# Decay exponents of an SSD scan from one matmul instead of five, with the masked product made on GpSimd

## The chip, the cores and the metric

The kernel runs on all 8 cores of one Trainium2 chip. Each core computes one prompt sequence and 16 of the 128 sample rows, with the same program and no exchange between cores. The metric is device time in microseconds (us) of the slowest core. Engines are called PE (matmul), DVE (vector), ACT (scalar function), POOL (GpSimd) and SP (which issues DMAs); each runs its own instruction stream in order and waits on semaphores.

## The reference, cut to what matters

One decoder layer with three token mixers (gated convolution, Mamba-2 SSD scan, attention over a memory), a gated merge and a SwiGLU. The change concerns the prompt's scan in chunks of 128 tokens, for 32 heads of 64 in 4 groups:

```python
xdt = xs * dt[..., None]
acum = cumsum(dt * a, axis=chunk)
seg = acum[i] - acum[j]
lmat = exp(where(j <= i, seg, -inf))
y_diag[i] = sum_j (C_i . B_j) * lmat[i, j] * xdt[j]
```

For each chunk and head there is a 128x128 matrix of decays: exp of the sum of dt*a over the tokens after j up to i, and zero above the diagonal.

## The kernel before, in words

The 2048 tokens are worked in four tiles of 512 (`t` = 0 to 3). Each tile has an input stage (steps xb, cv, xT: projection, width-4 convolution as four matmuls with diagonal weights `dg` on the shifted copy `xb`, transposes), a scan stage with other projections filled in, a merge and a SwiGLU. Weights come through three slots `WR`; in the first tile they are loaded from f32 by DMAs that POOL issues, and later mostly from a bf16 copy by DMAs that SP issues. The work of the 16 sample rows is spread through the tiles.

All engines walk through one list, `ORDER`, and each does its own part of every step. For the scan stage `scan_order` writes this list: 75 slots `h`, in each of which the scan's own steps stand in a fixed lag, followed by filler steps (z, q, A1 to A4, gate, proj, attention) until PE's planned work, counted in units per step, has reached h+1 of 75 parts. A scan has 16 pairs `p` of group and chunk (four groups, four chunks), and each pair two halves of four heads, so 32 half steps `u`. A slot is some 2.5 us, and a pair takes four slots. Steps of the scan, with the engine that does the work:

- CB (one per group): PE makes C.B of the group's four chunks, 128x512; ACT copies it to `CBs`, which lies in the tile MCt.
- SA(u): PE fills a PSUM bank with the exponents of four heads. A matmul of the identity with a mask (-30000 above the diagonal) writes the bank, and four matmuls of 128 columns add, for each head, the cumulative sum over i, with the broadcast column of `dtab` (dt*a) as weights and the triangle `tri_b` as the moving operand. ACT then takes four exponentials with a bias of its own for each head, `nbi` = ln dt - acum[j], into `Lt`. So dt of the source token is inside the exponent.
- MT(u): DVE multiplies `Lt` with `CBs` to `MT`, in the tile MCt. S1(u), three slots later: PE multiplies it with the tokens `xs_v`, in a bank of its own.
- prep(p), decay(p), Dx (in step YO): POOL multiplies x with the decay to the chunk's end (`xdd`, line 1979), the state `Sf` with the chunk's decay (line 1989), and x with D (line 2008). YO: PE applies and updates the state. SU, S2a, S2b, S2c on DVE and Sc on ACT follow; S3, ynb, S4, S5 normalize and transpose the result, and in S3 POOL takes a power (line 1997) after a sum over a square on ACT.
- Step dt2, in the input stage: DVE finishes dt, and ACT takes ln dt for `nbi`, before the first Silu of the convolution.

In the fourth tile the step s_yn 2 is in the filler between the four z steps and q: a power of 64 columns on POOL for the sample rows (line 2055).

## Time and profile before

| | |
|---|---|
| runs of the kernel, median (lowest to highest) | 2019.64 us (2017.71 to 2020.85) |
| profiled execution, span of the slowest core | 2015.5 us |
| spans of the 8 cores | 1989.5 to 2015.5 us |
| PE, DVE, ACT, POOL busy | 1845.1, 980.9, 904.9, 431.5 us |
| chain that ended last | PE 70%, DMA 14%, issue 5%, DVE 5%, ACT 4% |

The profile is of one execution on the slowest core, core 0. Of that execution no time is recorded beside its span. Times of matmuls overlap one another, since they are pipelined: the distance between starts says what one takes of PE, the duration does not. An idle time in a row names in brackets what ended it. PEld is the loading of weights, which can run beside a matmul.

### The profile page before, as it was taken

What the parts mean: (1) busy time and instruction counts of PE and PEld (TensorE: products, weight loads), DVE (VectorE), ACT (ScalarE), POOL (GpSimd) and SP (SyncE); (2) the same over time, 40 slices, a digit from 0 to 9 for tenths busy, and PEclk for the clock granted to TensorE, in tenths of its full rate; (3) what the DMA queues carried; (4) which work ended last, traced back from release to release, by engine and by line L of the source; (5) the groups of instructions that cost most, each with busy time, mean ns of one, the idle gap of its engine ahead of it and who ended that gap; (6) DMA issues with size and microseconds to landing.
All of it is one profiled execution on the core that took longest, in us unless ns stands there. A gap on an engine that the chain in (4) does not pass through costs nothing.

```text
span 2015.5 us, 36995 instructions; the slowest of 8 cores (1989.5 to 2015.5 us)
## 1 busy us (share of the span) xinstructions
PE 1845.1 (92%) x12040; PEld 934.0 (46%) x12258; DVE 980.9 (49%) x2204; ACT 904.9 (45%) x2046; POOL 431.5 (21%) x570
## 2 busy tenths in 40 slices
PE   4899989879899999988999999988999999999997
PEld 2544544344344554434444454434444445554553
DVE  4447786132134787433425488723434468742212
ACT  4455664023155665312517576512435567631311
POOL 0013442000001434103310243302321053310000
PEclk9999999999999999998999999999999999999999
DMA  8697779999979787987975455587985323256553
GB/s 199 123 186 152 139 137 187 191 226 191 188 200 211 184 186 171 242 202 194 262 206 190 118 143 141 147 220 180 250 225 193 140 100 111 106 158 148 156 123 101
DMA packets 63178, 348.97 MB, mean 173 GB/s; under 512 B 7136, under 2 KB 8800, under 8 KB 36864
## 3 DMA queue, kind: packets, MB, share of 16 engines
q0 software_dynamic: 27968, 161.30, 44.3%
q1 hardware_dynamic: 35024, 185.29, 26.7%
q8 instruction: 105, 1.72, 0.3%
q14 instruction: 81, 0.66, 0.1%
HBM read 405.18 MB, written 69.56 MB: 236 GB/s over the span
## 4 chain that ended last, share of the span: by engine, by line
PE 70%; DMA 14%; issue 5%; DVE 5%; ACT 4%; DVEq 0%; ACTq 0%; POOL 0%; SPq 0%; POOLq 0%
PE ps L750 34%; DMA WR<-wpk 9%; PE ps L1048 6%; PE ps L980 5%; PE ps L842 4%; PE ps L824 3%; PE ps L997 3%; DMA wsc<-WR 2%; DMA WR<-wsc 2%; PE ps L755 1%; PE ps L1009 1%; PE ps L869 1%; PE ps L867 1%; PE ps L920 1%; PE ps L834 1%
## 5 line engine op out<-in xcount | busy, mean ns | idle before, releaser
L750 PE MATMUL ps<-G,WR 128*128 128x512 bf16 (+1 forms) x4038 | 914.4, 374 | 64.2 <-DMA WR<-wpk 41.3
L750 PEld LDWEIGHTS ps<-G,WR 128*128 128x128 bf16 x4160 | 397.5, 99 | 469.1 <-issue 88.0
L1944 POOL DMA_DIRECT2D WR<-wpk x115 | 63.8, 554 | 861.4 <-PE ps L755 241.3
L1533 DVE SCALAR_TENSOR_TENSOR sA<-sA,ps 128x512 f32<-128x512 f32 x96 | 66.0, 687 | 242.8 <-PE ps L997 151.7
L1527 DVE TENSOR_TENSOR HB<-sA,ps 128x512 bf16<-128x512 f32 x88 | 60.3, 688 | 235.9 <-PE ps L750 173.8
L1333 ACT ACTIVATE Ltt<-ps,nbi 128x128 bf16<-128x128 f32 x512 | 146.6, 375 | 53.9 <-PE ps L869 53.4
L1048 PE MATMUL ps<-WR,HB 128*128 128x512 bf16 x688 | 156.1, 385 | 5.5 <-DMA WR<-wpk 4.5
L1442 ACT ACTIVATE sA<-ps 128x512 f32<-128x512 f32 x88 | 52.2, 597 | 169.0 <-PE ps L750 168.9
L980 PE MATMUL ps<-G,WR 128*128 128x512 bf16 x502 | 119.2, 379 | 5.6 <-DVE G L1767 4.6
L842 PE MATMUL ps<-WR,G 128*128 128x512 bf16 x495 | 116.0, 381 | 4.3 <-DVE PTt L1527 3.3
L997 PE MATMUL ps<-YN,WR 128*128 128x512 bf16 x502 | 117.7, 385 | 0.5
L1048 PEld LDWEIGHTS ps<-WR,HB 128*128 128x128 bf16 x704 | 68.7, 99 | 90.5 <-issue 12.6
L824 PE MATMUL ps<-xb,dg 128*128 128x512 bf16 x368 | 97.0, 381 | 2.9 <-DVE dg L1530 1.3
L1208 ACT ACTIVATE G<-ps 128x512 bf16<-128x512 f32 (+2 forms) x73 | 51.7, 728 | 104.4 <-PE ps L777 74.8
L1979 POOL TENSOR_TENSOR xddt<-HB,dsd 128x512 bf16<-128x512 bf16 x64 | 67.5, 1055 | 82.2 <-DVE Btok L1639 73.6
L1428 ACT ACTIVATE sA<-ps 128x512 f32<-128x512 f32 x64 | 38.2, 597 | 103.4 <-PE ps L750 77.3
L1208 ACT ACTIVATE xb<-ps 128x512 bf16<-128x512 f32 x96 | 57.7, 601 | 60.0 <-PE ps L750 59.7
L1527 DVE TENSOR_TENSOR X<-X,ps 128x512 f32<-128x512 f32 x32 | 21.9, 686 | 126.8 <-PE ps L1048 126.8
L1629 DVE COPY histB<-xb 128x3 bf16<-128x3 bf16 x96 | 19.8, 206 | 130.4 <-ACT xb L1208 128.8
L1435 ACT ACTIVATE sA<-ps 128x512 f32<-128x512 f32 x32 | 19.1, 596 | 140.1 <-PE ps L750 140.1
L1995 POOL TENSOR_TENSOR gst<-gst,eps 128x1 f32<-128x1 f32 x64 | 13.4, 209 | 315.1 <-ACT ynbt L1347 315.1
L997 PEld LDWEIGHTS ps<-YN,WR 128*128 128x128 bf16 x512 | 50.9, 99 | 63.5 <-issue 5.4
(258 smaller groups left out, 2807.1 us busy)
## 6 DMA issues: line engine op xcount, KB each, us to landing
WR<-wpk POOLq DMA_DIRECT2D x73, 1024.0 KB, 11.9
WR<-wsc SPq DMA_DIRECT2D x71, 1024.0 KB, 6.1
wsc<-WR SPq DMA_DIRECT2D x27, 1024.0 KB, 10.1
WR<-wpk POOLq DMA_DIRECT2D x32, 768.0 KB, 9.2
WR<-wsc SPq DMA_DIRECT2D x32, 768.0 KB, 5.2
G<-st_ssmT POOLq DMA_DIRECT2D x12, 1024.0 KB, 12.8
sssmT<-G POOLq DMA_DIRECT2D x12, 1024.0 KB, 9.2
wsc<-WR SPq DMA_DIRECT2D x12, 768.0 KB, 7.8
```

What stands on the lines that cost most here:

```text
L750: ins = pe.eng.matmul(bank[:, t0:t0 + cn], w3[:, k, c0:c0 + 128], G1[:, k, t0:t0 + cn], start=k == 0, stop=k == 7)
L824: ins = pe.eng.matmul(bank[:, :], dg[n % 2][:, k, :], xb[n % 2][:, k:k + T], start=k == 0, stop=k == 3)
L842: ins = pe.eng.matmul(bank[:, :], G1[:, k, j * 128:(j + 1) * 128], w3[:, k, :], start=k == 0, stop=k == 7)
L980: ins = pe.eng.matmul(bank[:, :], w3[:, k, :], src[:, k, :], start=k == 0, stop=k == 7)
L997: ins = pe.eng.matmul(bank[:, :], w3[:, k, :], YN[:, k, :], start=k == 0, stop=k == 15)
L1048: ins = pe.eng.matmul(banks[j][:, :], hT_v[:, k0 + k, j * 128:(j + 1) * 128], w3[:, k, :], start=k0 + k == 0, stop=k0 + k == 21)
L1208: return act.eng.activation(out=out, in_=in_, func=AF.Copy, scale=scale)
L1333: ins = act.eng.activation(out=Lt[n % 3][:, hh, :], in_=BANK[step][:, hh * 128:(hh + 1) * 128], func=AF.Exp, bias=nbi[:, h0 + hh:h0 + hh + 1])
L1527: return dve.eng.tensor_tensor(out=out, in0=in0, in1=in1, op=op)
L1533: return dve.eng.scalar_tensor_tensor(out=out, in0=in0, scalar=scalar, in1=in1, op0=op0, op1=op1)
L1944: eng.dma_start(out=WR[i % NSLOT][:, 0:n], in_=src).then_inc(loaded(i)[0], 16)
L1979: eng.tensor_tensor(out=xdd[n % 2].rearrange(h8, h=8), in0=xs_v[:, j, g * 512:(g + 1) * 512].rearrange(h8, h=8), in1=fap(dsd4[:, j, g * 8: ...
```

## The change

SA becomes one matmul. POOL makes, for each half step, a product R of 512 columns: the triangle (j <= i) times dt*a of each of four heads, row by row. PE multiplies the constant `later_b` (1 where j > i) with R, which gives for each head the sum of dt*a over the tokens after j up to i, and zero above the diagonal. ACT takes one exponential of 512 columns without a bias. The mask moves into the eviction of CB, which becomes a product with `tri_b` on DVE instead of a copy on ACT. dt no longer stands in the exponent: POOL makes a second product xd, x times dt, into `xt`, and S1 reads that. ln dt, `dtc` and `nbi` go. R uses the two buffers of `dg` and xt those of `xb`, so a tile's input stage waits for the scan before it. The planned weight of SA falls from 18 to 8 units.

```diff
@@ scan_order: slots and PE weights of the steps
-            o.append((("SA", h // 2), 18))
+            o.append((("SA", h // 2), 8))
+        if h % 2 == 0 and h // 2 + 1 < 2 * NP:
+            o.append((("R", h // 2 + 1), 0))
+        if h % 4 == 2 and h // 4 < NP:
+            o.append((("xd", h // 4), 0))
...
-    out, done, at = [("CB", 0)], 0, 0
+    out, done, at = [("R", 0), ("CB", 0)], 0, 0
@@ tiles
+    R = [dg[i][:].rearrange("p k c -> p (k c)") for i in range(2)]
+    xt = [xb[i][:, 0:512] for i in range(2)]
...
-    dtc = dtn
-    nbi = sb("nbi", [128, 128])
-    lndt = nbi
+    lndt = sb("lndt", [128, 128])
...
-    mneg_b = cstb[:, 2, :]
+    later_b = cstb[:, 2, :]
@@ pe_program
             elif kind == "SA":
...
-                pe.wait_ge(S("dtab"), t + 1)
                 bank = take(RS, step, (S("Lt"), n + 1))
-                pe.eng.matmul(bank[:, :], ident_b, fap(mneg_b, [[0, 4], [1, 128]]), start=True, stop=False)
-                for hh in range(4):
-                    ins = pe.eng.matmul(bank[:, hh * 128:(hh + 1) * 128], fap(dtab[:, j, h0 + hh:h0 + hh + 1], [[0, 128]]), tri_b, start=False, stop=hh == 3)
-                ins.then_inc(S("L_mm"), 1)
+                pe.wait_ge(S("R"), n + 1)
+                pe.eng.matmul(bank[:, :], later_b, R[n % 2], start=True, stop=True).then_inc(S("L_mm"), 1)
             elif kind == "S1":
...
+                pe.wait_ge(S("xd"), t * 16 + p + 1)
                 pe.wait_ge(S("MT"), n + 1)
                 for hh in range(4):
-                    h, hl = g * 8 + half * 4 + hh, half * 4 + hh
-                    ins = pe.eng.matmul(bank[:, hl * 64:(hl + 1) * 64], MT[n % 3][:, hh, :], xs_v[:, j, h * 64:(h + 1) * 64], start=True, stop=True)
+                    cols = slice((half * 4 + hh) * 64, (half * 4 + hh + 1) * 64)
+                    ins = pe.eng.matmul(bank[:, cols], MT[n % 3][:, hh, :], xt[p % 2][:, cols], start=True, stop=True)
@@ act_program
-            elif kind == "dt2":
-                t = step[1]
-                act.wait_ge(S("dt_v"), t + 1)
-                act.eng.activation(out=lndt[:], in_=dtc[:], func=AF.Ln).then_inc(S("lndt"), 1)
...
+                act.wait_ge(S("BY_mm"), t * 32)
                 copy(xb[n % 2][:, 3:3 + T], bank[:, :]).then_inc(S("xb_cp"), 1)
...
-            elif kind == "CB":
-                _, t, g = step
-                act.wait_ge(S("CB_mm"), t * 4 + g + 1)
-                act.wait_ge(S("MT"), t * 32 + (g - 1) * 8)
-                copy(CBs[g % 2].rearrange("p g i -> p (g i)"), BANK[step][:, :]).then_inc(S("CB_ev"), 1)
             elif kind == "SA":
...
                 act.wait_ge(S("MT"), n - 2)
-                act.wait_ge(S("nb"), t + 1)
-                h0 = u // 2 % 4 * 32 + u // 8 * 8 + u % 2 * 4
-                for hh in range(4):
-                    ins = act.eng.activation(out=Lt[n % 3][:, hh, :], in_=BANK[step][:, hh * 128:(hh + 1) * 128], func=AF.Exp, bias=nbi[:, h0 + hh:h0 + hh + 1])
-                ins.then_inc(S("Lt"), 1)
+                act.eng.activation(out=Lt[n % 3].rearrange("p h i -> p (h i)"), in_=BANK[step][:, :], func=AF.Exp).then_inc(S("Lt"), 1)
@@ dve_program
-                ts(dtc[:], dtt[:], 1e-18, ALU.max).then_inc(S("dt_v"), 1)
...
+                dve.wait_ge(S("BY_mm"), t * 32)
+                dve.wait_ge(S("L_mm"), t * 32)
                 dve.eng.tensor_copy(b[:, 0:3], histB[:, c, :])
...
-                dve.wait_ge(S("lndt"), t + 1)
-                tt(nbi[:], lndt[:], acs[:, 0:128], ALU.subtract).then_inc(S("nb"), 1)
...
+            elif kind == "CB":
+                _, t, g = step
+                dve.wait_ge(S("CB_mm"), t * 4 + g + 1)
+                dve.wait_ge(S("MT"), t * 32 + (g - 1) * 8)
+                tt(CBs[g % 2], BANK[step][:, :].rearrange("p (j i) -> p j i", j=4), fap(tri_b, [[0, 4], [1, 128]]), ALU.mult).then_inc(S("CB_ev"), 1)
@@ pool_program
+            if kind == "R":
+                _, t, u = step
+                n = t * 32 + u
+                p, half = u // 2, u % 2
+                pool.wait_ge(S("dtab"), t + 1)
+                pool.wait_ge(S("cv_mm"), (t + 1) * 24)
+                pool.wait_ge(S("L_mm"), n - 1)
+                h0 = p // 4 * 8 + half * 4
+                eng.tensor_tensor(out=R[n % 2].rearrange("p (h i) -> p h i", h=4), in0=fap(tri_b, [[0, 4], [1, 128]]),
+                                  in1=fap(dtab[:, p % 4, h0:h0 + 1], [[1, 4], [0, 128]]), op=ALU.mult).then_inc(S("R"), 1)
+            elif kind == "xd":
+                _, t, p = step
+                n = t * 16 + p
+                g, j = divmod(p, 4)
...
+                pool.wait_ge(S("BY_mm"), 2 * (n - 1))
+                eng.tensor_tensor(out=xt[n % 2].rearrange(h8, h=8), in0=xs_v[:, j, g * 512:(g + 1) * 512].rearrange(h8, h=8),
+                                  in1=fap(dtt[:, j * 32 + g * 8:j * 32 + g * 8 + 1], [[1, 8], [0, 64]]), op=ALU.mult).then_inc(S("xd"), 1)
@@ _consts
-    c[:, 2, :] = np.where(i < j, -30000.0, 0.0).astype(np.float32)
+    c[:, 2, :] = (j > i).astype(np.float32)
```

## Rows read from the trace of the kernel before

**Rows 1.** Page, part 1: busy us, share of the span, instructions.

```profile
PE 1845.1 (92%) x12040; PEld 934.0 (46%) x12258; DVE 980.9 (49%) x2204; ACT 904.9 (45%) x2046; POOL 431.5 (21%) x570
```

**Rows 2.** Stretches of the span: busy us and instructions by engine, clock, DMA share.

```profile
142.00:165.00 23.00, 18.69 (x159) 10.14 (x160) 19.49 (x32) 12.08 (x26) 5.82 (x7) 0.98 0.72 120
346.00:600.00 254.00, 217.30 (x1072) 102.01 (x1090) 65.93 (x141) 72.75 (x122) 14.84 (x28) 0.95 0.93 200
642.00:840.00 198.00, 188.67 (x1369) 99.15 (x1396) 141.25 (x262) 120.70 (x342) 74.94 (x102) 0.99 0.82 191
```

**Rows 3.** Timeline of PE in the second scan: start us, us, instruction.

```profile
701.85 0.38 PE L867 MATMUL ps<-cstb 128*128 128x512 bf16 x1
702.06 0.39 PE L869 MATMUL ps<-cstb,dtab 128*128 128x128 bf16 x4
702.28 0.39 PE L950 MATMUL ps<-cstb,sCt 128*128 128x128 bf16 x4
```

**Rows 4.** Groups of instructions by line: busy us, mean ns, idle before.

```profile
L1333 ACT ACTIVATE Ltt<-ps,nbi 128x128 bf16<-128x128 f32 x512 | 146.6, 375 | 53.9 <-PE ps L869 53.4 <-DVE MCt L1527 0.3
...
L1527 DVE TENSOR_TENSOR MCt<-Ltt,MCt 128x512 bf16<-128x512 bf16 x128 | 74.3, 581 | 8.0 <-ACT Ltt L1333 7.8
...
L1979 POOL TENSOR_TENSOR xddt<-HB,dsd 128x512 bf16<-128x512 bf16 x64 | 67.5, 1055 | 82.2 <-DVE Btok L1639 73.6 <-PE ps L895 8.1
...
L1527 DVE TENSOR_TENSOR HB<-sA,ps 128x512 bf16<-128x512 f32 x88 | 60.3, 688 | 235.9 <-PE ps L750 173.8 <-ACT sA L1442 62.0
...
L869 PE MATMUL ps<-cstb,dtab 128*128 128x128 bf16 x512 | 49.9, 220 | 0.0
```

**Rows 5.** Timeline of all engines, fourth scan, 1656 to 1662.5 us.

```profile
1656.75 0.55 POOL L1997 TENSOR_TENSOR gst<-gst,mhalf 128x1 f32<-128x1 f32 x1
...
1657.02 0.60 ACT L1313 ACTIVATE sA<-ps 128x512 f32<-128x512 f32 x1 [0.74 <-PE ps L842]
...
1661.92 0.38 PE L867 MATMUL ps<-cstb 128*128 128x512 bf16 x1
```

**Rows 6.** Timeline of all engines, third tile, 1060 to 1063 us.

```profile
1060.14 0.31 ACT L1275 ACTIVATE nbi<-dtn 128x128 f32<-128x128 f32 x1 [1.75 <-DVE dtn L1530]
...
1062.60 0.38 PE L834 MATMUL ps<-cstb,sCt 128*128 128x128 bf16 x4 [0.96 <-ACT sCt L1296]
```

**Rows 7.** Timeline of all engines, fourth scan, 1614 to 1631.5 us.

```profile
1615.06 10.61 POOL L2055 TENSOR_TENSOR YN<-YN,mhalf 128x64 f32<-128x64 f32 x1
...
1622.99 0.38 PE L867 MATMUL ps<-cstb 128*128 128x512 bf16 x1
...
1623.43 5.34 PE L750 MATMUL ps<-G,WR 128*128 128x512 bf16 x24
1625.65 1.03 POOL L1979 TENSOR_TENSOR xddt<-HB,dsd 128x512 bf16<-128x512 bf16 x1
...
1626.65 1.22 POOL L1989 TENSOR_TENSOR Sf<-Sf,eac 128x512 f32<-128x512 f32 x1
...
1630.22 0.38 PE L892 MATMUL ps<-Sbf,CT 128*128 128x512 bf16 x1 [1.44 <-ACT Sbf L1208]
```

**Rows 8.** Timeline of PE after the first scan, at a wait for weights.

```profile
415.17 9.53 PE L1009 MATMUL ps<-WR,HB 128*128 128x512 bf16 x32 [5.40 <-DMA WR<-wpk]
```

**Rows 9.** Stretches behind two waits of PE, columns as in rows 2.

```profile
416.00:425.00 9.00, 9.00 (x39) 3.91 (x39) 3.46 (x5) 3.09 (x6) 0.00 (x0) 0.77 1.03 236
...
1628.00:1634.00 6.00, 4.11 (x20) 1.69 (x20) 5.83 (x9) 4.16 (x12) 4.55 (x4) 0.83 0.53 176
```

**Rows 10.** Tile MCt: min/median/max ns of one, first and last start.

```profile
L1527 DVE TENSOR_TENSOR MCt<-Ltt,MCt x128: 405/418/3756, 149.3 to 1774.7; 128x512 bf16<-128x512 bf16 x128
```

**Rows 11.** Timeline of all engines, third scan, 1206.5 to 1213.5 us.

```profile
1207.42 0.78 POOL L1952 DMA_DIRECT2D X<-cache_v  x1
...
1207.81 3.76 DVE L1527 TENSOR_TENSOR MCt<-Ltt,MCt 128x512 bf16<-128x512 bf16 x1
...
1213.05 0.38 PE L950 MATMUL ps<-cstb,sCt 128*128 128x128 bf16 x4 [1.82 <-DVE sCt L1530]
```

More of the change, by code:

```diff
@@ L862, in pe_program @@
                 n = t * 32 + u
-                p, half = u // 2, u % 2
-                j, h0 = p % 4, p // 4 * 8 + half * 4
-                pe.wait_ge(S("dtab"), t + 1)
                 bank = take(RS, step, (S("Lt"), n + 1))
-                pe.eng.matmul(bank[:, :], ident_b, fap(mneg_b, [[0, 4], [1, 128]]), start=True, stop=False)
-                for hh in range(4):
-                    ins = pe.eng.matmul(bank[:, hh * 128:(hh + 1) * 128], fap(dtab[:, j, h0 + hh:h0 + hh + 1], [[0, 128]]), tri_b, start=False, stop=hh == 3)
-                ins.then_inc(S("L_mm"), 1)
+                pe.wait_ge(S("R"), n + 1)
+                pe.eng.matmul(bank[:, :], later_b, R[n % 2], start=True, stop=True).then_inc(S("L_mm"), 1)
             elif kind == "S1":
@@ L1970, in pool_program @@
                     cast_load(i)
-            if kind == "prep":
+            if kind == "R":
[12 more added lines that the diff above has]
+                g, j = divmod(p, 4)
+                pool.wait_ge(S("xT_a"), (t + 1) * 10)
+                pool.wait_ge(S("xT_d"), (t + 1) * 10)
+                pool.wait_ge(S("hst"), (t + 1) * 24)
+                pool.wait_ge(S("BY_mm"), 2 * (n - 1))
+                eng.tensor_tensor(out=xt[n % 2].rearrange(h8, h=8), in0=xs_v[:, j, g * 512:(g + 1) * 512].rearrange(h8, h=8),
+                                  in1=fap(dtt[:, j * 32 + g * 8:j * 32 + g * 8 + 1], [[1, 8], [0, 64]]), op=ALU.mult).then_inc(S("xd"), 1)
+            elif kind == "prep":
                 _, t, p = step
```

## The prediction

> **What bounds the kernel now.** I read the page's busy times first: PE 1845 of 2015.5 us, POOL 431 [rows 1]. Then I cut the span into stretches [rows 2]. The kernel does four token tiles one after another, and each has a scan stage of about 200 us in which the changed work lies: about 142 to 346, 642 to 840, 1128 to 1322 and 1604 to 1800. In the second, PE is busy 188.7 of 198.0 us, DVE 141.2, POOL 74.9. So the scan is bound by PE's own instruction stream, in an order written out by hand; the other engines have room but run in order too. Two stretches differ: at the start of the first scan DVE is busy 19.5 of 23 us, and after it (346 to 600) the DMA engines are busy 0.93 of the time, because weights are fetched in f32 there. What is taken out of PE in a scan is therefore worth its full time wherever no other engine comes late. The page's idle columns alone don't show who would; the timelines do.
>
> **The change, part by part.** The profiled execution has a span of 2015.5 us, the runs a median of 2019.64: 4.1 us lie outside the span or between executions, and the change touches nothing there. I make the sum on the span and take it off the median.
>
> *PE, step SA (128 of them, 32 per scan).* Before: one 128x512 matmul that adds the mask and four 128x128 ones with four weight loads. Starts tell the price, not the durations, which overlap: the mask matmul starts at 701.85, the first of the four at 702.06, the next step at 702.28 [rows 3]. So the mask takes 0.21 us and the four together 0.22, weight loads hidden. The count agrees: 512 small ones, four for each of 128 steps [rows 4]. After: one 128x512 matmul, priced as the mask's, 0.21. Saved: 0.216 x 128 = 27.6 us. S1 keeps its shape (its right side comes from another tile).
>
> *ACT.* Four exponentials of 375 ns (146.6 us busy in all, 286 ns each) become one of 512 columns; the nearest row, a 512-column ACT instruction on PSUM, is 0.60 us [rows 5]. ACT loses some 70 us of work, none of it on the path; it makes the product on DVE ready half a microsecond earlier. I count nothing. CB's 16 evictions leave ACT for DVE.
>
> *The removed Ln (step dt2).* In the third tile ACT stands 1.75 us before this Ln, waiting for DVE, then loads a table and does the first Silu; PE waits 0.96 us for that Silu [rows 6]. Without the Ln the table load follows the copy in front, and that wait goes. The same wait of about 1.0 stands in the second and fourth tile: 2.9 us gained. Bounds: 0 and 2.9.
>
> *POOL.* 128 products R and 64 products xd, each 512 columns of bf16 with a broadcast operand like xdd, 1055 ns [rows 4]: 203 us, 51 per scan. POOL rises from 75 to 126 us of a scan of 191: it is not full. What counts is its order. R(u) stands three slots (of some 2.5 us) ahead of SA(u). For R of even u the POOL instruction in front is the second half of step S3 (the power); I went through all 52 such pairs, and the shortest distance from that to SA is 4.6 us: end at 1657.30, SA at 1661.92 [rows 5]. R and xd need 2.1 of it. For odd u two products, prep and decay go ahead; those distances are 5.5 us and more from decay's end. So in the ordinary cycle R is hidden by this lead; should a product take twice the row, the lead would still hold it.
>
> One place is not ordinary. In the fourth tile the sample's power on POOL (L2055) takes 10.61 us, from 1615.06, and prep(1) and decay(0) run behind it at 1625.65 and 1626.65 to 1627.87 [rows 7]. R(3) stands behind decay(0); R(2) ahead of the power. Before, SA(3) ran at 1622.99, in the middle of it. After: the power starts some 0.3 earlier, R(3) is done at about 1627.87 - 0.3 + 1.05 = 1628.6, while PE arrives at 1622.99 - 0.65 = 1622.3. PE waits 6.3 us. Behind SA(3) on PE stand the rest of q and the first A projections (5.34 us, row at 1623.43); they give POOL the time to catch up, so that the old wait of 1.44 us at 1630.22 falls away. The clock adds to it: after a wait of 5.40 us, 32 matmuls took 9.53 us [rows 8] where 24 at full clock take 5.34, that is 7.1 for 32; granted was 0.77 [rows 9], between the two levels of 1.2 and 2.4 GHz. That is 2.5 us; before, this place already paid 1.0 (0.83 for 6 us). Together 6.3 + 2.5 - 1.4 - 1.0 = 6.4 us lost. Bounds: 0, if the planner's new step weights move the order, and 9.
>
> *DVE.* CB's product takes 0.69 us as the nearest PSUM one does [rows 4], 16 times; it has a slot sequence of six before its first reader, so 0 on the path. At the start of the first scan, where DVE sets the pace, I don't credit the first four SAs: 0.9 us. Dropping nbi, dtc and their waits is worth nothing: they lie between scans.
>
> *DVE against POOL.* This is the price that decides the size. The product MT on DVE has a median of 418 ns, a maximum of 3756 [rows 10] and a mean of 581 [rows 4]: 128 x 0.163 = 20.9 us lost today. Why: at 1207.42 POOL issues a DMA and runs three products behind it without a gap; MT starts at 1207.81 and ends only as they do, and PE then waits 1.82 us for what stood behind it on DVE [rows 11]. In the fourth tile, where POOL issues no loads in the scan, such collisions end with the POOL instruction in progress. "GPSIMD Engine Reference" of the Trainium skill, section 8. Key points, says that GpSimd shares its SBUF interfaces with VectorE, in contention with instructions that have two SBUF inputs; MT is one, and the trace agrees. By that rule the change adds to the loss with every new product; what it would cost is the third rival below. From rows: POOL's products go from 3 to 6 per cycle, so the loss at least doubles, +20.9 us on DVE. Of the 3.34 us lost at 1207.81 PE felt 1.82, 0.55; others show nothing at PE, so the bounds are 0 and 0.55 x 20.9 = 11.5. S1 comes three slots behind MT, which covers the short ones; runs get longer, which leans the other way. I take 8.
>
> Sum: -27.6 - 2.9 + 6.4 + 0.9 + 8 = -15.2 us. Span 2000.3; median 2004.4.
>
> **The rivals.**
> 1. *Only the pow wait costs.* DVE's new losses are all covered: -27.6 - 2.9 + 6.4 = -24.1, 1995.5 us. For it: PE is not busy for only 9.3 us of the second scan, with DVE already colliding. Against: DVE is at 0.71 there [rows 2].
> 2. *The first tile's gain is swallowed* by the weight loads after it, 0.93 busy [rows 2]: 6.9 us less, -8.3, 2011.3. Against: loads are issued as slabs come free, so they would start earlier too.
> 3. *POOL's longer runs make DVE the bound: slower.* A cycle's POOL work becomes R, xd, prep, decay, R, Dx, 6.3 us in one piece out of some 9.9. If MT is held for the whole run, the loss grows with number and length, fourfold: 62.7 us more, and at 0.55 PE loses 34.5: -27.6 - 2.9 + 6.4 + 0.9 + 34.5 = +11.3, 2030.9 us. It decides from where the new loss passes 42 us (23.2/0.55), which is three times today's in all. Other two-input sums on DVE would add to it. Against: decay and R wait for ACT and PE, which leaves gaps.
> 4. *The weights of the planner or late products cancel the gain*, within 0.2%: 2019.6.
>
> **How the numbers follow.** Chances: forecast 0.45, rival 1 0.24, rival 2 0.08, rival 3 0.15, rival 4 0.08. A difference of 0.2% (4 us) is about what a measurement can tell from none. Faster: 0.45 + 0.24 + 0.08 = 0.77; same 0.08; slower 0.15. The range goes from rival 1 with the pow wait absent (-28, 1991) to some way into rival 3 (2024), which leaves out about 0.15; the likeliest case alone has 1998 to 2011.
>
> **What would show it.** SA as one matmul of 0.21 us from start to start. A wait of PE for POOL of about 6 us at SA(3) of the fourth tile, behind L2055, and none of note for R elsewhere. MT's mean well above 581 ns while its median stays; the first wait of PE for Silu gone in three tiles. PE busy some 27 us less. I am wrong if PE's waits in the scans, DVE or POOL behind them, grow by more than 20 us, or if R takes far more than 1.06 us.

## The result, and the profile after

The changed kernel is slower: 2100.59 us median of four runs (2096.63 to 2110.77) against 2020.24, a ratio of 1.0413 with an interval of 1.0385 to 1.0441, some 83 us. The forecast was 2004.4, and its range ended at 2024. The profiled execution has a span of 2108.9 us on the slowest core, core 3, and took 2110.77 us in all. Below, "+12 us" for a run means its ratio less one, times the 2018 us of the kernel before.

Page, part 1, then part 4, of the changed kernel, to be read against [rows 1]:

```profile
PE 1884.9 (89%) x11746; PEld 917.6 (44%) x11746; DVE 1082.8 (51%) x2212; ACT 832.7 (39%) x1642; POOL 639.9 (30%) x762
...
PE 58%; DMA 17%; DVE 12%; issue 9%; ACT 4%; DVEq 1%; POOL 0%; ACTq 0%; SPq 0%; POOLq 0%
```

PE has fewer instructions and is busy 40 us longer. POOL gained 208 us of work, where 203 had been worked out; DVE gained 102 us, though its new work is only CB's product, 16 times 0.68 us, less a few small removed ones. The chain that ended last spends 12% on DVE and almost nothing on POOL, so it is mostly not the new products themselves that PE waits for.

The four scans, from the first matmul of CB to the first of step proj. First the kernel before (length, busy us of PE, PEld, DVE, ACT and POOL with counts, clock, DMA share, GB/s), then the changed kernel:

```profile
139.40:351.60 212.20, 196.69 (x1526) 105.22 (x1554) 158.58 (x298) 124.44 (x342) 74.88 (x102) 0.99 0.80 158
642.60:842.90 200.30, 191.57 (x1382) 100.38 (x1409) 142.60 (x264) 120.56 (x341) 75.89 (x104) 0.99 0.82 194
1128.70:1324.70 196.00, 189.13 (x1383) 99.76 (x1410) 138.95 (x280) 119.19 (x325) 69.85 (x92) 1.00 0.55 147
1604.80:1802.80 198.00, 191.76 (x1386) 100.76 (x1411) 133.87 (x277) 119.81 (x333) 74.45 (x83) 0.99 0.32 110
```

```profile
145.20:383.50 238.30, 204.90 (x1424) 101.05 (x1425) 184.12 (x302) 106.78 (x242) 125.86 (x150) 0.93 0.69 138
682.40:901.80 219.40, 195.81 (x1280) 95.05 (x1281) 171.43 (x268) 101.93 (x241) 128.00 (x154) 0.95 0.75 168
1185.50:1396.80 211.30, 191.46 (x1281) 94.11 (x1282) 167.98 (x284) 100.54 (x225) 125.65 (x145) 0.98 0.52 137
1678.10:1895.00 216.90, 195.27 (x1282) 95.80 (x1283) 158.93 (x281) 102.86 (x233) 129.25 (x132) 0.95 0.30 99
```

Nearly all of the loss lies here: the scans are 79.4 us longer together (885.9 against 806.5). DVE is busy 25 to 29 us more in each, POOL some 51 to 56 as forecast, and the granted clock falls from 0.99 or 1.00 to between 0.93 and 0.98.

The groups of instructions that changed (busy us, mean ns, idle before), to be read against [rows 4]:

```profile
L1971 POOL TENSOR_TENSOR dg<-cstb,dtab 128x512 bf16<-128x512 bf16 x128 | 136.3, 1065 | 121.5 <-PE ps L828 97.7 <-PE ps L869 23.7
L1515 DVE TENSOR_TENSOR MCt<-Ltt,MCt 128x512 bf16<-128x512 bf16 x128 | 111.2, 869 | 1.0 <-ACT Ltt L1322 0.9
L1515 DVE TENSOR_TENSOR yb<-yb,sB 128x512 f32<-128x512 f32 x64 | 92.2, 1440 | 11.1 <-DVE yb L1515 11.1
...
L1981 POOL TENSOR_TENSOR xb<-HB,dtt 128x512 bf16<-128x512 bf16 x64 | 74.0, 1157 | 0.0
L1515 DVE TENSOR_TENSOR yb<-yb,HB 128x512 f32<-128x512 f32 x64 | 49.7, 777 | 0.0
...
L1518 DVE TENSOR_SCALAR sCt<-sCt,smx 128x256 bf16<-128x256 bf16 x64 | 43.8, 726 | 3.4
```

The first and fourth are R and xd, at 1065 and 1157 ns as priced (1055). MT's mean went from 581 to 869 ns [rows 4]; that was foreseen in kind. Not foreseen were the others: the sum of yb with POOL's product Dx went from 911 to 1440 ns, yb with HB from 722 to 777, and the scaling of the attention weights sCt, which has one SBUF input, from 381 to 726. The four groups of DVE together were busy 200.5 us before and 296.9 now.

How it looks. Timeline of all engines in the fourth scan of the changed kernel (start us, us, instruction, wait before it):

```profile
1779.67 1.05 POOL L1971 TENSOR_TENSOR dg<-cstb,dtab 128x512 bf16<-128x512 bf16 x1
...
1779.77 1.23 DVE L1515 TENSOR_TENSOR MCt<-Ltt,MCt 128x512 bf16<-128x512 bf16 x1
...
1780.67 1.24 POOL L1981 TENSOR_TENSOR xb<-HB,dtt 128x512 bf16<-128x512 bf16 x1
...
1781.19 1.80 DVE L1518 TENSOR_SCALAR sCt<-sCt,smx 128x256 bf16<-128x256 bf16 x2
1781.87 1.04 POOL L1991 TENSOR_TENSOR xddt<-HB,dsd 128x512 bf16<-128x512 bf16 x1
...
1782.87 1.04 POOL L2001 TENSOR_TENSOR Sf<-Sf,eac 128x512 f32<-128x512 f32 x1
...
1783.14 0.38 PE L950 MATMUL ps<-cstb,sCt 128*128 128x128 bf16 x4 [1.09 <-DVE sCt L1518]
...
1783.87 1.04 POOL L1971 TENSOR_TENSOR dg<-cstb,dtab 128x512 bf16<-128x512 bf16 x1
1784.36 1.10 DVE L1515 TENSOR_TENSOR yb<-yb,sB 128x512 f32<-128x512 f32 x1 [0.17 <-DVE yb L1515]
1784.87 1.49 POOL L2020 TENSOR_TENSOR sB<-HB,cons 128x512 f32<-128x512 bf16 x1
```

POOL's six products R, xd, xdd, decay, R, Dx run from 1779.67 to 1786.36 without a gap. MT begins inside R and takes 1.23 us in place of 0.42, ending 0.3 after R does; the two scalings that follow take 1.80 us and end just after the product of xdd; PE then waits 1.09 us for them. It goes the other way too: Dx, some 1.04 us alone, takes 1.49 behind the sum on DVE. So in these rows an instruction of one engine stands until that of the other ends, in turn. The Trainium skill, "SBUF — State Buffer", section "SBUF: two separate sides", describes this as a lock held for a whole instruction by the one that starts first; these rows agree.

In the first three scans, where POOL also issues loads, one DVE instruction can be held for a whole run of products. Timeline of the third scan:

```profile
1215.87 0.78 POOL L1944 DMA_DIRECT2D X<-cache_v  x1
...
1216.39 4.61 DVE L1515 TENSOR_TENSOR MCt<-Ltt,MCt 128x512 bf16<-128x512 bf16 x1
...
1216.67 1.06 POOL L1991 TENSOR_TENSOR xddt<-HB,dsd 128x512 bf16<-128x512 bf16 x1
...
1219.67 1.03 POOL L2020 TENSOR_TENSOR sB<-HB,cons 128x512 f32<-128x512 bf16 x1
```

This MT starts during POOL's DMA instruction, 0.28 us ahead of the first of four products, and ends 0.3 us behind the last. Here the engines do not take turns by instruction, as they do in the fourth scan and as that description would have it. Of MT, the sum of yb with Dx and the pairs of scalings of sCt, 20 took over 3 us, all in the first three scans; the kernel before has 3. An undisturbed instruction of the four groups takes 0.42 us (MT), 0.69 and 0.68 (the sums of yb) or 0.48 (a pair of scalings). Against that the four groups lose some 140 us here, 71 of them in these 20, and some 44 before, 9 of them in the 3. The plainest sign of the hold is MT itself: all 52 that started with no POOL instruction under way took 0.41 to 0.43 us, and the 76 others 1.18 on average.

What the waits do to the clock. Timeline of PE 14 us later, then two stretches (columns as above):

```profile
1797.21 0.28 PE L882 MATMUL ps<-xb,MCt 128*128 128x64 bf16 x4 [1.39 <-DVE yb L1515]
...
1799.20 3.15 PE L846 MATMUL ps<-WR,G 128*128 128x512 bf16 x7 [0.67 <-DVE HB L1521]
```

```profile
1791.50:1795.00 3.50, 3.50 (x17) 1.56 (x16) 3.39 (x7) 2.81 (x5) 3.50 (x4) 1.00 0.46 192
1799.20:1802.40 3.20, 3.20 (x8) 1.13 (x9) 1.22 (x3) 0.00 (x0) 0.00 (x0) 0.51 0.02 5
```

Two waits of 1.39 and 0.67 us, and the seven matmuls behind them run at 0.51 of the clock, the 1.2 GHz level: 0.45 us each, where the stretch before ran at 1.00 and sixteen of the same shape took 3.62 us, 0.23 each. The waits are 2.1 us; what they cost behind them is another 1.6 (3.15 less 7 x 0.22).

PE's waits in the fourth scan (us in total, times, longest), changed kernel:

```profile
PE ps L869 <- POOL dg L1971: 6.5, 1, 6.5
PE ps L882 <- DVE yb L1515: 3.8, 3, 2.2
PE ps L980 <- DVE G L1759: 3.1, 1, 3.1
PE ps L950 <- DVE sCt L1518: 2.2, 2, 1.1
PE ps L869 <- DVE MCt L1515: 1.8, 1, 1.8
```

The one wait for POOL is SA(3) behind the sample power, 6.5 us where 6.3 was forecast; nearly all the rest is DVE.

Executions in which the cores of one die had a lower clock than the others are left out of every comparison, and e1, whose profile is such a one, is read on core 0 of its other die, all other profiles on their slowest core.

### The profile page after: what moved, and what is told of

Same layout as the page of the kernel before. It is cut to its first block, busy times and chain, and to the rows that moved or that the text cites. A ratio compares the mean times of both kernels' runs of the same rounds, so it can differ in the third digit from the quotient of the medians.

```text
span 2108.9 us, 36386 instructions; the slowest of 8 cores (2085.7 to 2108.9 us)
## 1 busy us (share of the span) xinstructions
PE 1884.9 (89%) x11746; PEld 917.6 (44%) x11746; DVE 1082.8 (51%) x2212; ACT 832.7 (39%) x1642; POOL 639.9 (30%) x762
## 4 chain that ended last, share of the span: by engine, by line
PE 58%; DMA 17%; DVE 12%; issue 9%; ACT 4%; DVEq 1%; POOL 0%; ACTq 0%; SPq 0%; POOLq 0%
PE ps L754 28%; DMA WR<-wpk 10%; PE ps L1048 6%; PE ps L980 4%; PE ps L828 3%; PE ps L997 3%; DMA wsc<-WR 3%; PE ps L846 3%; DMA WR<-wsc 2%; DVE yb L1515 2%; DVE MCt L1515 2%; PE ps L1009 1%; PE ps L759 1%; DVE sCt L1518 1%; DMA YN<-x_prompt 1%
## 5 line engine op out<-in xcount | busy, mean ns | idle before, releaser
L754 PE MATMUL ps<-G,WR 128*128 128x512 bf16 (+1 forms) x4160 | 947.3, 379 | 71.1 <-DMA WR<-wpk 50.1
L1971 POOL TENSOR_TENSOR dg<-cstb,dtab 128x512 bf16<-128x512 bf16 x128 | 136.3, 1065 | 121.5 <-PE ps L828 97.7
L846 PE MATMUL ps<-WR,G 128*128 128x512 bf16 x512 | 130.0, 407 | 14.6 <-DVE HB L1521 5.9
L980 PE MATMUL ps<-G,WR 128*128 128x512 bf16 x512 | 124.1, 386 | 9.4 <-DVE G L1759 8.1
L1430 ACT ACTIVATE sA<-ps 128x512 f32<-128x512 f32 x88 | 52.3, 597 | 171.9 <-PE ps L754 171.7
L1515 DVE TENSOR_TENSOR MCt<-Ltt,MCt 128x512 bf16<-128x512 bf16 x128 | 111.2, 869 | 1.0 <-ACT Ltt L1322 0.9
L1322 ACT ACTIVATE Ltt<-ps 128x512 bf16<-128x512 f32 x128 | 76.3, 596 | 69.9 <-PE ps L869 67.7
L1515 DVE TENSOR_TENSOR yb<-yb,sB 128x512 f32<-128x512 f32 x64 | 92.2, 1440 | 11.1 <-DVE yb L1515 11.1
L846 PEld LDWEIGHTS ps<-WR,G 128*128 128x128 bf16 x512 | 50.7, 102 | 77.5 <-issue 30.6
```

The lines of the kernel that those rows point to most:

```text
L754: ins = pe.eng.matmul(bank[:, t0:t0 + cn], w3[:, k, c0:c0 + 128], G1[:, k, t0:t0 + cn], start=k == 0, stop=k == 7)
L846: ins = pe.eng.matmul(bank[:, :], G1[:, k, j * 128:(j + 1) * 128], w3[:, k, :], start=k == 0, stop=k == 7)
L980: ins = pe.eng.matmul(bank[:, :], w3[:, k, :], src[:, k, :], start=k == 0, stop=k == 7)
L1322: act.eng.activation(out=Lt[n % 3].rearrange("p h i -> p (h i)"), in_=BANK[step][:, :], func=AF.Exp).then_inc(S("Lt"), 1)
L1515: return dve.eng.tensor_tensor(out=out, in0=in0, in1=in1, op=op)
L1971: eng.tensor_tensor(out=R[n % 2].rearrange("p (h i) -> p h i", h=4), in0=fap(tri_b, [[0, 4], [1, 128]]), in1=fap(dtab[:, p % 4, h0:h0 + 1] ...
```

## The experiments

To compare runs I use a small ledger for each profiled kernel: the length of its four scans, the waits of PE in them (all waits that PE's timeline prints, added up), the rest (length less waits, which is PE running), and the busy time of the four DVE groups above.

| kernel | ratio to before (interval) | scans | waits | rest | DVE groups |
|---|---|---|---|---|---|
| before | | 806.5 | 31.1 | 775.4 | 200.5 |
| changed | 1.0413 (1.0385 to 1.0441) | 885.9 | 98.1 | 787.8 | 296.9 |
| e1, no products | 1.0053 (1.0026 to 1.0079) | 811.4 | 56.3 | 755.1 | 218.3 |
| f2, no products, weight 18 | 0.9927 (0.9901 to 0.9954) | 791.3 | 38.5 | 752.8 | 201.2 |
| a18, changed, weight 18 | 1.0299 (1.0276 to 1.0322) | 866.6 | 80.1 | 786.5 | 273.7 |
| e2, before + products | 1.0254 (1.0228 to 1.0280) | 858.2 | 61.5 | 796.7 | 281.2 |
| e6, before + memsets | 1.0055 (1.0038 to 1.0073) | 813.5 | 36.7 | 776.8 | 224.6 |
| n2, before + one-input | 1.0209 (1.0141 to 1.0278) | 836.4 | 49.7 | 786.7 | 251.1 |

Of the changed kernel's 98.1 us of waits 83.7 are for DVE, 6.5 for POOL and 5.2 for weights; of the 31.1 before, 20.8 are for DVE. Each row is one core of one execution. On a second core of f2's profile, with the same span, the scans are 795.9 us long, so a few us in these columns decide nothing; the ratios come from several executions each.

Theory 1 after the result: POOL's 192 new products hold up DVE, and PE waits for DVE. Rivals: the products come late in POOL's queue (A); DVE's own new work (B); PE's new pattern and the clock (C).

**e1: the change without its products.**

```diff
-                pe.wait_ge(S("R"), n + 1)          # SA
-                pe.wait_ge(S("xd"), t * 16 + p + 1)  # S1
-            if kind == "R":  ...                   # POOL, both products
-            elif kind == "xd":  ...
```

> The changed kernel with both POOL products (R and xd) left out: SA and S1 read what the convolution stage left in those tiles, so decays and dt x are missing from the output. All else of the change stays: one matmul per SA, one exponential of 512, CB's eviction with the mask on DVE, no Ln. Theory 1 (POOL's new products hold up DVE, and PE waits for DVE): with POOL's load back at that of the kernel before, only the savings are left, 25 to 30 us under the kernel before, about 1992 us, and the mean of the MT product on DVE falls from 869 to near 581 ns. Rival A (R and xd reach PE too late in POOL's queue): the same time, so this run does not tell A from 1. Rival B (the CB eviction moved to DVE makes DVE too slow by itself): it stays well above the kernel before, 2050 us or more. Rival C (the single matmul with a product of another tile is itself slower, or the clock falls by PE's new pattern): stays above 2019 us, with a granted clock near 0.96 and few waits.

Measured +11 us. The products are most of the loss (72.6 us between this and the changed kernel), but what is left is not the saving: 25 to 30 us below was expected. MT's mean was 657, not 581, and the scaling of sCt 559 ns. Something else in the change costs some 40 us. The two groups, MT and sCt, without products:

```profile
L1513 DVE TENSOR_TENSOR MCt<-Ltt,MCt 128x512 bf16<-128x512 bf16 x128 | 84.1, 657 | 0.3 <-ACT Ltt L1320 0.3
...
L1516 DVE TENSOR_SCALAR sCt<-sCt,smx 128x256 bf16<-128x256 bf16 x64 | 33.2, 559 | 3.4
```

**e2: the kernel before with the products, which nobody reads.**

```diff
+            o.append((("R", h // 2 + 1), 0))   # even slots, and ("xd", h // 4) as in the change
+            if kind == "R":  ...               # POOL: the product into dg
+            elif kind == "xd":  ...            # POOL: the product into xb
```

> The kernel before, with the 192 POOL products of the change added in the same slots and with the same waits, but nobody reads them; the computation is unchanged. Theory 1: DVE is held as in the changed kernel, and PE waits for it; the time rises by what the changed kernel lost against its own savings, 80 to 110 us, to 2100 to 2130 us, with MT's mean near 870 ns. Rival A (late products): nobody waits for them, so 0 to 5 us more than the kernel before, apart from prep and decay queued behind them. Rival B: no change, 2020 us.

Measured +51 us: A and B are out as the main cause, since no one waits for these products, and DVE has no new work. It is less than 80 to 110. MT's mean is 906 ns and sCt's 756:

```profile
L1534 DVE TENSOR_TENSOR MCt<-Ltt,MCt 128x512 bf16<-128x512 bf16 x128 | 116.0, 906 | 5.7 <-ACT Ltt L1340 5.7
...
L1537 DVE TENSOR_SCALAR sCt<-sCt,smx 128x256 bf16<-128x256 bf16 x64 | 45.8, 756 | 3.4
```

**e3 and e4: 128 and 64 of the products.**

```diff
 # e3, from the changed kernel: no xd; exp with bias ln dt, S1 on x
-                act.eng.activation(out=Lt[n % 3]..., in_=BANK[step][:, :], func=AF.Exp)
+                for hh in range(4): ... func=AF.Exp, bias=lndt[:, h0 + hh:h0 + hh + 1]
 # e4, from the kernel before: xd on POOL, nbi without ln dt
+                pe.wait_ge(S("xd"), t * 16 + p + 1)
```

> The changed kernel with dt back in the exponent (Ln of dt, four exponentials with it as bias, S1 on x itself), so without xd: 128 new products on POOL in place of 192, full computation. Theory 1: the loss of some 110 us against the run without products shrinks about in the number of products, to 65 to 80 us, so 2055 to 2075 us. Rival A, if it is xd that comes late: about 1995 us; if it is R: 2095 to 2105 us. Rival B: 2100 us.

> The kernel before with dt taken out of the exponent and multiplied into x on POOL: 64 new products, five matmuls and four exponentials per SA as before, CB on ACT, no Ln of dt; full computation. Theory 1: a third of the products; 15 to 40 us more than the kernel before less 3 for the Ln, so 2030 to 2057 us, with MT's mean between 600 and 700 ns. Rival A, if it is R that comes late: 2017 us; if xd: near 2100 us. Rival B: 2017 us.

Measured +62 us (1.0285 to 1.0332) and +18 us (1.0054 to 1.0124). The loss goes about with the number: 18 by 64 is 0.28 us of time for each product, 51 by 192 (e2) is 0.27, and 72.6 by 192 (changed against e1) 0.38. e3 lies 51 us above e1, 0.40 for each of 128, its four exponentials and Ln included. So it is neither R alone nor xd alone, and a product of 1.06 us on an engine with room costs about a third of itself. Two expectations missed: e3 took longer than 2055 to 2075 us, and MT's mean in e4 is 578 ns where 600 to 700 was expected. e4's four groups lose only 10 us against the kernel before, in the sums of yb and in sCt, and in e3 sCt is held most (859 ns, MT 652). So which DVE instruction is held depends on where the products fall.

**f1 and f2: the eviction of CB, and the order.** The run without products left three suspects: CB on DVE, the order of the list, and the one exponential. The change sets the weight of an SA in the planner from 18 to 8, so that filler steps move.

```diff
 # f1, from the kernel before
-  (ACT) copy(CBs[g % 2]..., BANK[step][:, :])
+  (DVE) tt(CBs[g % 2], BANK[step]..., fap(tri_b, [[0, 4], [1, 128]]), ALU.mult)
 # f2, from e1
-            o.append((("SA", h // 2), 8))
+            o.append((("SA", h // 2), 18))
```

> The kernel before with one part of the change: CB's 16 evictions, with the mask, on DVE in place of ACT (the mask matmul stays, so the result is the same). The run without the products ended 11 us above the kernel before where 25 to 30 below was expected; which part of the rest eats the 36 to 40 us is open. If it is CB's eviction: 2030 us or more, with PE waits behind DVE in the scans grown by 10 us or more. If it is not: within 4 us of the kernel before.

> The run without the products (R and xd left out, so decays and dt x are missing from the output) with the weight of an SA set back from 8 to 18, so that the written order of steps is that of the kernel before. If the order eats the saving of the single matmul: 1990 to 1997 us, with DVE's scaling of sCt back at 381 ns from 559 and the waits in the scans back from 56 us to some 31. If DVE's pace or the CB eviction eats it: about 2025 us, as without this edit.

f1: +3 us, with an interval from -1 to +7: nothing that can be told from none. f2: -15 us (-20 to -9), 2004.9 us where 1990 to 1997 was expected if the order ate all of the saving; the one number is worth 25 us, and rival C is out, since the single matmul pays in this order. In that order sCt is back at 395 ns and MT at 589:

```profile
L1513 DVE TENSOR_TENSOR MCt<-Ltt,MCt 128x512 bf16<-128x512 bf16 x128 | 75.4, 589 | 0.5 <-ACT Ltt L1320 0.4
...
L1516 DVE TENSOR_SCALAR sCt<-sCt,smx 128x256 bf16<-128x256 bf16 x64 | 22.6, 395 | 3.4
```

POOL's work is the same in e1 and f2, 295 and 294 us of the scans. What differs is the order, and with it where DVE's work falls against POOL's: the four groups shrink by 17.1 us, PE's waits by 17.8, of which those for sCt by 6.6 (9.2 to 2.6).

**e6: memsets in place of the products.** Two memsets of 512 columns for each product, unread: 200.1 us of POOL in 384 instructions.

```diff
-                eng.tensor_tensor(out=R[n % 2]..., in0=fap(tri_b, ...), in1=fap(dtab...), op=ALU.mult)
+                eng.memset(R[0], 0.0)
+                eng.memset(R[1], 0.0)
```

> The kernel before with 384 memsets on POOL in the places of the 192 products, two for each product: they read nothing and nobody reads them; the computation is unchanged. With the products in their place it took 2.5% longer. If DVE is held because two-input products on POOL and DVE collide: MT stays near 581 ns (POOL reads nothing from SBUF now), DVE's scaling of sCt, which has one input, may still be held; the time rises by 0 to 15 us. If what costs is that prep, decay and Dx queue behind more work on POOL: as much as the memsets' time is of the products' time, so 25 to 50 us.

Measured +11 us, a fifth of the products' 51 for the same POOL time:

```profile
L1534 DVE TENSOR_TENSOR MCt<-Ltt,MCt 128x512 bf16<-128x512 bf16 x128 | 82.7, 646 | 6.3 <-ACT Ltt L1340 6.2
L1990 POOL MEMSET dg<- 128x512 bf16 x128 | 66.8, 522 | 0.0
...
L1537 DVE TENSOR_SCALAR sCt<-sCt,smx 128x256 bf16<-128x256 bf16 x64 | 27.1, 556 | 3.4
```

So a longer queue on POOL, for prep, decay and Dx, is not what costs. MT's mean rises by 65 ns with memsets and by 325 with products, and that of sCt, with one input, from 381 to 556 ns. The means alone don't show what the memsets hold, since e1, with no new work on POOL, has 657 and 559. The trace does:

```profile
278.62 1.73 DVE L1534 TENSOR_TENSOR MCt<-Ltt,MCt 128x512 bf16<-128x512 bf16 x1
279.03 1.04 POOL L2039 TENSOR_TENSOR sB<-HB,cons 128x512 f32<-128x512 bf16 x1
...
757.28 1.64 DVE L1537 TENSOR_SCALAR sCt<-sCt,smx 128x256 bf16<-128x256 bf16 x2
```

37 MTs started beside a memset: 30 took 0.41 or 0.42 us, as undisturbed, and the other 7 (1.33 to 1.73) all ended 0.3 us behind a product Dx that followed the memset, as in the first two rows. The pair of scalings in the third row lies across four memsets and takes 1.64 us in place of 0.48, and one more pair does the same. So memsets hold sCt and not MT. The same section of "SBUF — State Buffer" in the Trainium skill says that a DVE instruction with two SBUF inputs contends only with a GpSimd one that reads SBUF, and one in a two-port mode with either; these rows agree, though whether the scaling of sCt runs in such a mode no row shows.

**a18, b8: the order, with the products and in the kernel before.** Each has the one weight changed.

> The changed kernel with the weight of an SA set back from 8 to 18, so that the filler projections stand between the scan's steps as in the kernel before; nothing else. Without the products this edit was worth 25 us. If the order costs the same beside the products: 2070 to 2080 us, some 58 us above the kernel before, which is also the sum of the run without products in that order (-15) and what reading products cost there (+72, the changed kernel against the run without products). If the products' hold on DVE covers the order's effect (the two losses are the same waits): 2090 to 2100 us. If the order was the larger part: below 2050.

> The kernel before with the weight of an SA set from 18 to 8, as the change did; nothing else. If the order by itself loses 25 us: about 2043 us, with the waits in the scans grown by some 20 us, most of them behind DVE. If the order loses only where SA is short (the filler then stands wrongly against DVE): within 5 us of the kernel before.

a18: +60 us, as expected; the loss splits into 75 for the products (a18 against f2), 23 for the order (changed against a18) and -15 for the rest. Undone the other way round, the two are 73 (changed against e1) and 25 (e1 against f2), so they nearly add up. The 75 include the power's wait at SA(3), 6.5 us and 2.05 of slow clock, which neither the kernels without the products nor e2 have. Without it some 15 us more are left than the unread products of e2 cost; why is open. The order shows most in one group: the sum of yb with Dx takes 1440 ns in the changed kernel and 954 in a18, 31.1 us in all, and none of these sums takes over 2.50 us there, where ten took over 3. b8: +12 us (1.0041 to 1.0078), half of what the order costs in the change and between its two expectations.

**e5, g18, g28: R made by ACT.** POOL gets no new work.

```diff
+  (ACT) for hh in range(4):
+            copy(R[n % 2][:, hh * 128:(hh + 1) * 128], tri_b, dta[:, h0 + hh:h0 + hh + 1])
 # dt in the exponent as in e3; SA's weight 8 (e5), 18 (g18), 28 (g28)
```

> R made by ACT: four copies of 128 columns for each SA, scaled by dt*A of their head, in place of the POOL product; dt back in the exponent with four exponentials (no xd), the rest as the changed kernel; full computation. POOL's work is that of the kernel before. If POOL's new products are what made the change slow: the time is that without products plus 3 for the Ln of dt, 2020 to 2032 us, and ACT at some 150 us busy of a 200 us scan. If ACT in its turn comes late: above 2045 us, with PE waits behind ACT. MT's mean is then near 660 ns as without products, or lower as the four exponentials make its start later.

> R made by ACT, dt in the exponent, and the weight of an SA at 18; full computation. If order and products are the two causes, this has neither: the run without products in the old order plus 3 for the Ln of dt, 1998 to 2010 us, faster than both kernels. If ACT's 150 us per scan come late in this order: 2020 us or more.

> As the run before it (R by ACT, dt in the exponent) with the weight of an SA at 28: the filler moves further from the slots of SA into the even ones. If room in the even slots, where DVE's products are read, is what helped from 8 to 18: a few us less than at 18. If each weight is only another chance arrangement: anything between 1995 and 2030 us, more than at 18 as likely as less.

e5: +9 us (1.0030 to 1.0061), inside its expected range. g18: the two executions left took 2019.0 and 2022.6 us against a median of 2016.0, too few for an interval, and no gain; 1998 to 2010 was expected. g28: +7 us (1.0013 to 1.0059), where a few us less than g18 was one expectation and chance the other. ACT is busy 153 us of a scan. Against f2, PE's waits in g18's scans grow by 9.5 us (38.5 to 48.0), 7.9 of them for ACT (12.3 to 20.2), and the rest of the scans by 6.4 (752.8 to 759.2). So some of the saving is lost behind ACT; the part of the clock and of the gaps wasn't told apart.

**n1, n3, n4, n2: where the loss sits.** n1 makes R on ACT, x dt on DVE, and keeps the one exponential; n3 and n4 move the scaling of sCt to ACT, in a18 and n1; n2 puts POOL operations with one SBUF input and a constant, unread, into the kernel before.

```diff
 # n2
-                eng.tensor_tensor(out=R[n % 2]..., in0=fap(tri_b, ...), in1=fap(dtab...), op=ALU.mult)
+                eng.tensor_scalar(out=R[n % 2]..., in0=fap(tri_b, ...), scalar1=2.0, scalar2=None, op0=ALU.mult)
 # n3, n4
-  (DVE) ts(pb[n % 2][:, hh, :], pb[n % 2][:, hh, :], s[:, 6 + hh:7 + hh], ALU.mult)
+  (ACT) copy(pb[n % 2][:, hh, :], pb[n % 2][:, hh, :], smx[n % 2][:, 6 + hh:7 + hh])
```

> The change without any new work on POOL, in the order of the kernel before (SA's weight 18): R by four scaled copies on ACT, dt x by one product on DVE, one exponential of 512, no Ln of dt; full computation. The version with dt in the exponent stayed within a few us of the kernel before, with ACT at 153 us of a scan. If ACT's load was what ate the saving there: ACT falls to some 135 us, and the time is that without products in that order, 2005, plus 0 to 8 for DVE's 64 new products, 2005 to 2013 us. If DVE's room is what limits: 2020 us or more, with PE waits behind DVE up.

> The changed kernel in the old order, with the scaling of the attention weights (sCt, 64 pairs) by ACT in place of DVE; full computation. Behind that scaling PE waited 15.9 of 80 us in the scans, the largest single group. If the waits are independent: these go, with the clock they cost, so 20 to 30 us less, 2048 to 2060 us. If DVE's hold only moves on to what stands behind it: 0 to 8 us less.

> The version with R on ACT and dt x on DVE, and the scaling of the attention weights moved to ACT too; full computation. If waits behind that scaling are worth what they are in the changed kernel: 3 to 6 us less than without, as PE waited only some 3 to 5 us for it where POOL has no new products, so 2000 to 2009 us; if ACT's added 0.5 us ahead of its exponentials cost as much: the same.

> The kernel before with 192 POOL operations of 128x512 in the places of the products, unread, with one input from SBUF and a constant in place of the second; the computation is unchanged. Two-input products cost 51 us there, memsets of equal POOL time 11 to 15. If any read of SBUF by POOL holds DVE: as the two-input products, in proportion to POOL's added time (0.25 us for each us of it). If only two-input reads do: as the memsets, 0.06 us for each us of it.

n1: +26 us (1.0094 to 1.0163), some 20 more than g18, with ACT down to 137 us of a scan: DVE, not ACT, is short here. Its 64 new products take 0.81 us each, and PE's waits for DVE in the scans are 43.8 us against 27.2 in g18, while those for ACT fall from 20.2 to 16.1. n3: +59 us (1.0272 to 1.0314) against a18's +60: PE's 15.9 us of waits for sCt on DVE become 7.2 on ACT, and waits behind other DVE work take their place (80.1 us of waits in all became 86.8). The hold is on DVE's whole stream; to relieve one reader gives nothing. n4: +17 us (1.0050 to 1.0114), 9 less than n1, by intervals that overlap, and still slower than before; 2000 to 2009 us or no gain was expected. n2: +42 us (28 to 56) for 301 us of POOL time, 0.14 us for each us of it, between memsets (0.06) and products (0.25):

```profile
L1989 POOL TENSOR_SCALAR dg<-cstb 128x512 bf16<-128x512 bf16 x128 | 203.6, 1591 | 109.2 <-PE ps L830 97.7 <-PE ps L875 11.4
L1534 DVE TENSOR_TENSOR MCt<-Ltt,MCt 128x512 bf16<-128x512 bf16 x128 | 98.7, 771 | 5.6 <-ACT Ltt L1340 5.6
```

Neither of its two expectations held: MT's mean is 190 ns above the kernel before, but below that with products of two inputs. In the trace an MT that started beside a one-input operation took at most 0.83 us, unless it ran on into a product Dx behind it, as the 9 that took 1.03 to 2.05 us did. Why one input holds MT so little, though each operation is longer, stays open.

**b13, b24: is the order a rule?**

> The kernel before with the weight of an SA at 13 (it has 18; at 8 it took 0.6% longer, and the changed kernel 22 us longer at 8 than at 18). Nothing else. If the loss grows as the weight falls, because the filler then leaves less room between the steps whose results DVE makes: half of it, some 6 us above the kernel before. If every weight is another chance arrangement of DVE's work against POOL's: anything from 10 us below to 20 us above, with the mean of DVE's scaling of sCt going with it (381 ns at 18, 545 at 8).

> The kernel before with the weight of an SA at 24, nothing else. If room helps: at or below the kernel before, 2010 to 2018 us. If every weight is another chance arrangement: anything from 10 us below to 20 us above. Should it be faster by over 0.2%, the arrangement by itself is worth more than what the change was meant to change.

b13: +7 us (1.0021 to 1.0051), b24: +1 (0.9986 to 1.0026). With 8 that makes 12, 7, 0, 1 us for 8, 13, 18, 24: the loss grows as the weight falls, and no weight was faster. The four numbers agree with the rule, but four orders are too few to rule chance out; sCt's mean goes with it but for the last (545, 449, 381, 432 ns), and why a lower weight sets DVE's work worse against POOL's was not tried. No run with the full computation was faster than the kernel before.

## Why the prediction was wrong, point by point

**SA on PE, -27.6.** Confirmed in its size from start to start: one matmul of 0.22 us where there were 0.43.

```profile
1791.33 0.38 PE L869 MATMUL ps<-dg,cstb 128*128 128x512 bf16 x1
1791.55 3.62 PE L846 MATMUL ps<-WR,G 128*128 128x512 bf16 x16
```

In f2, where little else differs (CB, the exponential, the Ln and the small steps around them), PE's running time in the scans falls by 22.6 us (775.4 to 752.8) and its waits rise by 7.4: what arrives earlier waits longer, and the scans are 15.2 us shorter. Of 30.5 us for SA and Ln, 15 are seen.

**The Ln, -2.9.** The waits of the convolution's transposes for ACT fell from 6.0 to 2.0 us in all. The lengths between scans vary by more than that from one execution to the next, so no gain is shown in the time.

**The power at SA(3), +6.4.** Confirmed: 6.5 us of wait against 6.3, and the 24 matmuls behind it took 7.39 us where they took 5.34 before [rows 7], 2.05 against the 2.5 taken.

**R hidden elsewhere.** Confirmed: no other wait of PE for POOL. This was the question that the prediction asked most about, and it was not where the cost was.

**CB on DVE, 0.** f1 shows +3 with an interval across zero.

**DVE against POOL, +8: the step that failed.** The products measured 75 us; with the power's 6.5 and 2.05 taken off, this term is some 66, an estimate from a18 and f2. It has three parts, of which the first and the third were wrong. First, the loss on DVE: the prediction doubled MT's 20.9 us, for which it took MT as the only one held. In a18 against f2, the four groups lose 72.5 us, 39.7 of it MT's, the rest sCt's and that of yb's sums. Second, what PE feels of it: 0.55 for each us lost was taken from one collision, and it came out near. PE's waits for DVE grow by 42.3 us, 0.58 of 72.5, and in the new order (changed against e1) by 41.1, 0.52 of 78.6. In e2, e3, e6 and n2, each against its kernel without the new work, it is 0.44 to 0.61, but 1.05 in e4, so that one collision gave it was partly luck. Of its own 11.5 the prediction then took 8. Third, the clock: for the power it added 2.5 us of slow clock to a wait of 6.3, but for these many small waits nothing. All waits together grow by 41.6 us (those for POOL and weights come on top, and those for ACT fall by 10.6), and the rest of the ledger rises by 33.7 us (786.5 against 752.8). The clock column (0.94, 0.95, 0.98, 0.95 against 0.98, 0.98, 0.99, 1.00) gives some 26 of it, an estimate: 752.8 times the ratio of the means, 0.988 by 0.955, less itself. The other 8 are gaps that the timeline doesn't print as waits, and weren't resolved. So 75 us = 42 of waits + 33 behind them, the power's place included.

**The order, 0.** The diff changes a weight in the first line, and the prediction spoke of it only as a bound of another term and, in its rival 4, as something that might cancel the gain. It is worth 23 us here, 12 in the kernel before.

**The rivals.** Rival 3, slower with DVE as what PE waits for, is what happened: its threshold was 42 us of new loss on DVE, and the changed kernel has 96.4 (296.9 less 200.5). Its mechanism, one instruction held for a whole run of products, is what the 20 long ones show; taken for every MT it was too strong (62.7 us more on MT, measured 36.9), and its 2030.9 us fell short as it priced MT alone, and neither clock nor order. Rival 2 isn't needed: with the same matmul in f2 the stretch between the first and the second scan has its old length (290.4 us, 291.0 before). Rival 1 had the waits of DVE covered, and they aren't. What spoke against it, gaps between POOL's products, isn't in the rows above: six run without one. That the median of MT stays (418 ns) was right, and so was, for the fourth tile, that collisions end with the POOL instruction in progress. The prediction's own sign of being wrong came: PE's waits in the scans grew by 67.0 us (31.1 to 98.1) where 20 was its limit, and PE was busy 40 us more, not 27 less.

The sum as measured: -15 (SA, Ln, CB and the exponential, with the waits and the clock that they bring) + 75 (products, the power's wait included) + 23 (order) = +83 us.

## What to carry to other kernels

An engine with room by the page (POOL, 21% busy before) isn't free if it holds up the one that your bound engine waits for: price a new POOL product by what DVE loses over all of its groups, here some 0.4 us for each product of 1.06 us, and not by POOL's own queue. Look for runs of POOL products without a gap: here they held one DVE instruction for up to 5.07 us. Waits that are spread thin cost nearly twice their length where the clock falls behind them (42 us of waits, 33 behind, of which the clock's part is an estimate), so add what the clock takes to every wait and not just to the long ones. A planner's weight in a diff is a change of its own; undo it alone before you credit or blame the operations.

## What the runs showed of the hardware that was not expected

A POOL operation of 128x512 bf16 with one input and a constant took 1591 ns, longer than the product of two inputs at 1065. A copy of only 128 columns on ACT with a scale for each partition took 394 ns, 162 us for the 512 of them:

```profile
L1209 ACT ACTIVATE dg<-cstb,dtx 128x128 bf16<-128x128 bf16 x512 | 162.1, 394 | 0.0
```

A memset of 512 bf16 columns on POOL took 522 ns, and 384 of them cost a kernel bound by PE 11 us.
